# Turning a down projection's first output tiles earlier, and adding the norm's squares on VectorE

## The diff under test

- In the sixth product (t1) the output tiles 0 to 3 are turned two at a time after its second and third strip, no longer one at a time after strips three to six; they are added to x, and their operands made, correspondingly earlier.
- The operand of the seventh product (b22, the last quadrant) is read and rounded during the fifth product, both lots, and the mixes that it needs come earlier.
- The squares of tiles 0 to 3 are made in the sixth and seventh product, into a buffer of their own, where the tiles 4 to 7 of a_hi come later; VectorE adds them during the seventh product. It also adds those of tiles 4 to 7, and the weighted ones. GpSimd adds none after a down projection and still clears acc and acc2.
- TensorE turns the last four tiles three matmuls earlier in the following two strips, after the first of the two at k 1.
- The norm's steps: before the second block the sums come after k 4 of their strip, no longer k 1, and the spread after k 4, no longer k 3. After layer 0's down projection the variance and one weight split move into the loop that makes kv, the spread moves from k 6 of one strip to k 1 of the next, and the first memory scores move from k 3 to k 6 there.

```diff
@@ -210,8 +210,8 @@
     a_at = first_row + KT * ROW
     f_hi = at("f_hi", [P, KT, S], R32, g0 + 16 * ROW)
     f_lo = at("f_lo", [P, KT, S], R32, g0 + 24 * ROW)
-    sq_down = at("sq_down", [P, 2, S], F32, g0 + 28 * ROW)
-    sq2 = at("sq2", [P, 2, S], F32, g0 + 30 * ROW)
+    sq_first = at("sq_first", [P, 2, 2, S], F32, a_at + 4 * ROW)
+    sq_rest = at("sq_rest", [P, 2, 2, S], F32, g0 + 28 * ROW)
     g_all = at("g_all", [P, 2 * PLAIN + PRODS, S], F32, g0)
     g_alt = at("g_alt", [P, 2 * PLAIN + PRODS, S], R32, g0)
     g_raw_a, g_raw = g_all[:, 0:PLAIN], g_all[:, 2 * PLAIN:]
@@ -250,9 +250,9 @@
     t43_hi = [at("t43_hi0", [P, 2, S], R32, p_at - 4 * ROW), at("t43_hi1", [P, 2, S], R32, w_at + 4 * ROW)]
     t43_lo = [at("t43_lo0", [P, 2, S], R32, p_at - 2 * ROW), at("t43_lo1", [P, 2, S], R32, w_at + 10 * ROW)]
 
-    def squares_in(v):
-
-        return sq_down if v in (V_MIX1, V_LAST) else sq
+    def squares_in(v, k, weighted=0):
+
+        return sq if v not in (V_MIX1, V_LAST) else (sq_first if k < KT // 2 else sq_rest)[:, weighted]
 
     def plain_bank(m, up):
 
@@ -309,7 +309,9 @@
     TWO_BANKS = (4, 5)
     DOWN_BANK = {"b11": 4, "t4": 6, "t3": 2, "t2": 0, "b21": 4, "t1": 0, "b22": 2}
     MIXED_OF = {"t3": "s3", "t2": "s2", "t1": "s1", "b22": "s4"}
-    MADE_AT = {1: (2, 4), 2: (2, 4), 3: (3, 4), 4: (1, 2), 5: (2, 3), 6: (2, 3)}
+    MADE_AT = {(0, 2): (1, 0), (0, 4): (1, 1), (1, 2): (2, 0), (1, 4): (2, 1), (2, 3): (3, 0), (2, 4): (3, 1),
+               (3, 1): (4, 0), (3, 2): (4, 1), (4, 2): (5, 0), (4, 3): (5, 1), (4, 4): (6, 0), (4, 5): (6, 1)}
+    SQUARED_AT = [(5, 4), (5, 5), (6, 0), (6, 1)]
     DOWN_TURNS = (4, 5, 6, 7, 0, 1, 6, 7)
     y_hi = at("y_hi", [P, KT, S], R32, g0)
     y_lo = at("y_lo", [P, KT, S], R32, g0 + 16 * K1)
@@ -831,10 +833,10 @@
             def squares(v, cols=S):
 
                 clear(v)
-                for k in range(KT):
+                for k in range(0 if v == V_MIX1 else KT):
                     pool.wait_ge(sq_ready, KT * v + k + 1)
                     pool.wait_ge(acc_ready, SQUARES * v + 1 + k)
-                    pool.tensor_tensor(acc[:, 0:cols], acc[:, 0:cols], squares_in(v)[:, k % 2, 0:cols],
+                    pool.tensor_tensor(acc[:, 0:cols], acc[:, 0:cols], squares_in(v, k)[:, k % 2, 0:cols],
                                        ALU.add).then_inc(acc_ready, 1)
 
             def power(v, tiles=TB):
@@ -890,13 +892,6 @@
 
             clear(V_LAST)
             pool.memset(acc2[:], 0.0).then_inc(acc2_ready, 1)
-            for k in range(KT):
-                pool.wait_ge(sq_ready, KT * V_LAST + k + 1)
-                pool.wait_ge(acc_ready, SQUARES * V_LAST + 1 + k)
-                pool.tensor_tensor(acc[:], acc[:], sq_down[:, k % 2, :], ALU.add).then_inc(acc_ready, 1)
-                pool.wait_ge(sq2_ready, k + 1)
-                pool.wait_ge(acc2_ready, k + 1)
-                pool.tensor_tensor(acc2[:], acc2[:], sq2[:, k % 2, :], ALU.add).then_inc(acc2_ready, 1)
             power(V_LAST)
             pool.wait_ge(norm_var, V_PRE + 1)
             pool.tensor_tensor(rs2[:], var[:], half[:], ALU.pow).then_inc(norm_pow, 1)
@@ -960,7 +955,7 @@
                         act.wait_ge(acc_ready, SQUARES * v)
                 if not first:
                     act.wait_ge(acc_ready, k + SQUARES * v)
-                act.activation(squares_in(v)[:, slot, 0:cols], src, ACT.Square).then_inc(sq_ready, 1)
+                act.activation(squares_in(v, k)[:, slot, 0:cols], src, ACT.Square).then_inc(sq_ready, 1)
 
             def operand(k, g):
                 dst = f_hi if g in (G_FFN0, G_FFN1) else a_hi
@@ -977,11 +972,6 @@
                 if isinstance(k, int):
                     operand(k, g)
                 square(v, k, slot, x[:, k, :], first=first)
-                if v == V_LAST:
-                    if not first:
-                        act.wait_ge(acc2_ready, k)
-                    act.activation(sq2[:, slot, :], x[:, k, :], ACT.Square,
-                                   scale=gains[:, G_FINAL, bass.ds(k, 1)]).then_inc(sq2_ready, 1)
                 if not isinstance(k, int):
                     operand(k, g)
 
@@ -1266,7 +1256,7 @@
                     act.activation(dst, raw[:, n % RAW, 0:KT * P], ACT.Copy).then_inc(w_hi_ready, 1)
 
                 def rounded(i, lot):
-                    if i:
+                    if 0 < i < 6:
                         act.wait_ge(blk_done, n0 + DOWN_FIRST[i - 1])
                     if DOWN_ORDER[i] in MIXED_OF:
                         act.wait_ge(mix_ready, mixes(layer, MIXED_OF[DOWN_ORDER[i]] + "+" * lot))
@@ -1289,7 +1279,7 @@
                     if v == V_LAST:
                         if not first:
                             act.wait_ge(acc2_ready, m)
-                        act.activation(sq2[:, slot, :], x[:, m, :], ACT.Square,
+                        act.activation(squares_in(v, m, 1)[:, slot, :], x[:, m, :], ACT.Square,
                                        scale=gains[:, G_FINAL, m:m + 1]).then_inc(sq2_ready, 1)
 
                 weights(1)
@@ -1311,21 +1301,23 @@
                         copied(c22[:], ps[:, 0:2, :], 6, down_out)
                     if s and s + 3 < DOWN:
                         weights(s + 3)
-                    if i + 1 < len(DOWN_ORDER) and at in MADE_AT[i + 1]:
-                        rounded(i + 1, MADE_AT[i + 1].index(at))
-                    if i == 5 and at == 5:
-                        turned_operand(0)
-                    if i == 6:
-                        if at < 3:
-                            turned_operand(at + 1)
-                        if at < 4:
-                            squares(at, at % 2, first=at < 2)
-                        if at in (4, 5, 6):
-                            following(n0 + DOWN + at - 4)
-                for m in range(4, KT):
+                    if (i, at) in MADE_AT:
+                        rounded(*MADE_AT[i, at])
+                    if i == 5 and at in (3, 4):
+                        turned_operand(2 * at - 6)
+                        turned_operand(2 * at - 5)
+                    if (i, at) in SQUARED_AT:
+                        squares(SQUARED_AT.index((i, at)), at % 2, first=i == 5)
+                    if i == 6 and at in (4, 5, 6):
+                        following(n0 + DOWN + at - 4)
+                act.wait_ge(acc_ready, SQUARES * v + 1 + KT // 2)
+                if v == V_LAST:
+                    act.wait_ge(acc2_ready, 1 + KT // 2)
+                for m in (4, 6):
                     turned_operand(m)
-                for m in range(4, KT):
-                    squares(m, m % 2)
+                    turned_operand(m + 1)
+                    squares(m, 0)
+                    squares(m + 1, 1)
 
             out_phase(N_OUT0, V_FFN0, G_FFN0)
             ffn(0, N_FFN0, V_FFN0, out_index(N_FFN0), N_FFN0 // RAW)
@@ -1335,6 +1327,8 @@
 
             act.wait_ge(lin_read, out_index(N_QM1))
             for k in range(KT):
+                if k == KT // 2:
+                    split(N_KV0 + 1, KT * P)
                 act.activation(kv_hi[:, k, :], x[:, k, :], ACT.Copy, scale=gains[:, G_KV, k:k + 1])\
                     .then_inc(kv_hi_ready, 1)
 
@@ -1367,9 +1361,9 @@
                     mem_evac(1, MEM_AT[1][n - 2], 0)
                 if n - 1 in SW_AT:
                     sw_evac(SW_AT[n - 1], 0)
-                if n > N_QM1 + 1:
+                if n > N_KV0:
                     split(n + 1, late_width(n + 1))
-                if n == N_QM1 + 2:
+                if n == N_KV0:
                     spread(V_MIX1, rstd[:])
                 if n - 2 in MEM_AT[1]:
                     mem_evac(1, MEM_AT[1][n - 2], 1)
@@ -2050,6 +2044,17 @@
                 def turned_operand(m):
                     operand(m, g, count + m + 1)
 
+                def square_added(m):
+                    v = V_LAST if layer else V_MIX1
+                    dve.wait_ge(sq_ready, KT * v + m + 1)
+                    dve.wait_ge(acc_ready, SQUARES * v + 1 + m)
+                    dve.tensor_tensor(acc[:], acc[:], squares_in(v, m)[:, m % 2, :], ALU.add).then_inc(acc_ready, 1)
+                    if layer:
+                        dve.wait_ge(sq2_ready, m + 1)
+                        dve.wait_ge(acc2_ready, m + 1)
+                        dve.tensor_tensor(acc2[:], acc2[:], squares_in(v, m, 1)[:, m % 2, :], ALU.add)\
+                            .then_inc(acc2_ready, 1)
+
                 def added(m):
                     dve.wait_ge(down_turn, KT * layer + m + 1)
                     dve.tensor_tensor(x[:, m, :], x[:, m, :], ps[:, DOWN_TURNS[m], :], ALU.add).then_inc(lin_read, 1)
@@ -2078,32 +2083,37 @@
                         first_mix(1)
                     if i == 2 and at in (1, 2):
                         second_mix(at - 1)
-                    if i + 1 < len(DOWN_ORDER) and at in MADE_AT[i + 1]:
-                        left(i + 1, MADE_AT[i + 1].index(at))
+                    if (i, at) in MADE_AT:
```

(60 more changed lines are left out.)

## The computation

```python
def rmsnorm(x, g):
    y = x * lax.rsqrt(jnp.mean(x * x, axis=-1, keepdims=True) + EPS)
    return y * g

for i in range(2):
    if i == 1:
        k, v = jnp.split(rmsnorm(x, kv_norm) @ w_kv, 2, axis=-1)
    h = rmsnorm(x, norm_mix[i])
    ...  # projections, mixing over tokens (layer 1: window attention), attention to mem
    x = x + jnp.concatenate([y_tok, y_mem], axis=-1) @ w_out
    h = rmsnorm(x, norm_ffn[i])
    x = x + (silu(h @ w_gate[i]) * (h @ w_up[i])) @ w_down[i]
x = rmsnorm(x, final_norm)
# second block
h = rms_norm(x, norm_pre)
proj = h @ w_in
...
x = x + rms_norm(merged @ w_out, norm_post)
```

## The kernel as it stood

| what | value |
|---|---|
| median of 3 runs | 1576.41 us (1575.86 to 1578.1) |
| the profiled execution's own time | 1577.52 us |
| its span | 1575.7 us |
| granted TensorE clock, mean | 0.995 |
| TensorE busy (matmul) | 1556.8 us, 99% |
| VectorE, ScalarE, GpSimd busy | 1149.6, 784.6, 153.3 us |

### One profiled run, no edit

One profiled execution on the slowest core, in us unless ns is written; L12 is line 12 of the kernel. 1 busy time (PEld: TensorE's weight loads), 2 busy tenths in 40 slices (PEclk: granted clock), 3 DMA queues, 4 the chain that ended last, 5 costly groups with the idle time before them and its releaser, 6 DMA issues.

```text
span 1575.7 us, 23261 instructions
## 1 busy us (share of the span) xinstructions
PE 1556.8 (99%) x8424; PEld 1295.0 (82%) x8424; DVE 1149.6 (73%) x1639; ACT 784.6 (50%) x1330; POOL 153.3 (10%) x145
## 2 busy tenths in 40 slices
PE   9999999999999999999999999989999999999998
PEld 7877888999988766778899988867777778888887
DVE  7666678888798766767889879867666657556566
ACT  6333334666666635644556666642455642233334
POOL 2000210000000200030000000064111112000000
PEclk9999999999999999999999999989999999999999
DMA  6522389973366531138999846544121121332344
GB/s 227 148 80 81 101 272 272 247 203 102 99 220 201 113 96 46 39 111 317 260 246 281 195 154 207 169 145 165 54 68 54 41 60 41 88 107 93 94 130 151
DMA packets 66418, 227.58 MB, mean 144 GB/s; under 512 B 7035, under 2 KB 10332, under 8 KB 62044
## 3 DMA queue, kind: packets, MB, share of 16 engines
q1 hardware_dynamic: 61264, 169.77, 34.1%
q0 software_dynamic: 4288, 54.53, 13.6%
q10 hardware_dynamic: 780, 2.13, 0.5%
HBM read 224.01 MB, written 56.92 MB: 178 GB/s over the span
## 4 chain that ended last, share of the span: by engine, by line
PE 84%; issue 8%; DVE 4%; DMA 3%; POOL 1%; ACT 1%; DVEq 0%; POOLq 0%; SPq 0%; ACTq 0%
PE ps L2676 15%; PE ps L2678 15%; PE ps L2677 15%; PE ps L2899 4%; PE ps L2898 4%; PE ps L2897 4%; PE ps L2905 3%; DMA raw<-w 3%; PE ps L3011 2%; PE ps L3013 2%; PE ps L3014 2%; PE ps L2907 2%; PE ps L3277 1%; PE ps L3299 1%; PE ps L3265 1%
## 5 line engine op out<-in xcount | busy, mean ns | idle before, releaser
L954 ACT ACTIVATE w_hi<-raw 128x1024 fp32r<-128x1024 f32 (+3 forms) x148 | 146.0, 987 | 239.1 <-PE ps L2678 213.2
L2676 PE MATMUL ps<-a_hi,w_hi 128*128 128x512 f32 x592 | 239.8, 405 | 1.3 <-DVE w_lo L1601 0.8
L1601 DVE TENSOR_TENSOR w_lo<-raw,w_hi 128x1024 fp32r<-128x1024 f32 (+3 forms) x148 | 180.6, 1220 | 74.9 <-ACT w_hi L954 74.2
L2678 PE MATMUL ps<-a_hi,w_lo 128*128 128x512 f32 x592 | 231.3, 391 | 0.0
L2677 PE MATMUL ps<-a_lo,w_hi 128*128 128x512 f32 x592 | 230.8, 390 | 0.0
L2676 PEld LDWEIGHTS ps<-a_hi,w_hi 128*128 128x128 f32 x592 | 111.2, 188 | 31.9 <-issue 7.8
L2678 PEld LDWEIGHTS ps<-a_hi,w_lo 128*128 128x128 f32 x592 | 111.1, 188 | 24.3
L2677 PEld LDWEIGHTS ps<-a_lo,w_hi 128*128 128x128 f32 x592 | 111.4, 188 | 20.4
L1636 DVE TENSOR_TENSOR tmp<-ps,rstd 128x512 f32<-128x512 f32 x57 | 39.1, 690 | 77.2 <-PE ps L2678 70.6
L2897 PE MATMUL ps<-plain_ops,b_hi 128*128 128x256 f32 x256 | 72.6, 284 | 0.0
L2898 PE MATMUL ps<-mixed_both,t_hi 128*128 128x256 f32 x256 | 72.6, 283 | 0.0
(11 more groups left out here) (562 smaller groups left out, 4180.2 us busy)
## 6 DMA issues: line engine op xcount, KB each, us to landing
raw<-w SPq DMA_DIRECT2D x134, 512.0 KB, 4.8
down_sums<-w_down POOLq DMA_DIRECT2D x12, 2816.0 KB, 13.6
raw<-w8b SPq DMA_DIRECT2D x62, 512.0 KB, 3.6
raw<-down_sums SPq DMA_DIRECT2D x40, 512.0 KB, 4.2
raw<-w_down SPq DMA_DIRECT2D x26, 512.0 KB, 4.1
down_sums<-down_sums POOLq DMA_DIRECT2D x4, 2816.0 KB, 19.4
w<-cmp_w SPq DMA_DIRECT2D x2, 2048.0 KB, 9.9
raw<-out_sums SPq DMA_DIRECT2D x8, 512.0 KB, 3.6
```

The lines of the kernel that those rows point to most:

```text
L954: act.activation(w_hi[:, slot, 0:w], raw[:, raw_slot, 0:w], ACT.Copy)\
L1601: dve.tensor_tensor(w_lo[:, slot, 0:w], raw[:, raw_slot, 0:w], w_hi[:, slot, 0:w].bitcast(F32), ALU.subtract).then_inc(w_lo_ready, 1)
L2676: pe.matmul(o, wh, a_h, start=start and at == 0, stop=False)
L2678: ins = pe.matmul(o, wl, a_h, start=False, stop=stop and at == kt - 1)
```

## A guess before measuring

TensorE was taken to set the end almost everywhere, its span being work plus waits. 8.3 us after the second down projection plus 2 us around the first gave about 10.5 us off 1576.4: 1566.0 us, range 1562.0 to 1570.5.

## Measured

The kernel now needs 0.82% less time.

The changed kernel takes 1563.73 us (median of four runs, 1562.29 to 1564.62); the kernel before took 1576.18 us beside it. The ratio is 0.9918 with a 95% interval of 0.99 to 0.9935: 12.4 us less, faster by 0.8%. The time lies inside the forecast range.

A forecast was written before the change was run, and what follows sets the result against it.

The forecast's parts named there:

- the clock loss: After the second down projection: TensorE's 0.71 clock for 12 us costs up to 3.5 us; nearly all would go.
- The sums asked for three k tiles (2 us) later: After the second down projection: asking later helps shrink the 5.1 us wait to under 0.5 us; no separate size given.
- Around layer 0's down projection: After the first down projection: 3.2 us saved, 2.3 us given back, clock loss perhaps staying; 1 to 2.5 us gained.
- the wait for kv_lo: After the first down projection: ScalarE begins kv_hi earlier, leaving 0.6 us of TensorE's 1.6 us wait.
- the fifth kv tile: After the first down projection: 0.4 us of new wait there.
- the wait for the diagonal: After the first down projection: nothing left of TensorE's 2.6 us wait.
- The scores at k 6: Layer 0's first memory scores: one k tile (0.7 us) covers 3.6 us; wait 2.9 us, was 0.6; 2.3 us given back.
- The way to slower: Fifth product: VectorE late with w_lo, TensorE waits some microseconds per layer, clock falls, 1581 us; chance of slower 0.03.

The follow-up runs named there:

- The repeated profile: The whole change run once more, nothing altered, against the kernel before on the same chip: 1563.79 us, ratio 0.9924.
- the adder alone: Kernel before with VectorE adding the squares and weighted squares after both down projections, no tile turned earlier, no norm step moved: 1563.89 us, ratio 0.9923.
- everything but the adder: Changed kernel with GpSimd adding the squares again after both down projections, the other parts kept: 1569.65 us, ratio 0.9956 against the kernel before.

## Review

### Why the prediction was right, and which of its sizes were off

- **The main cause of the measured outcome is who adds the squares after the second down projection.** The kernel before with VectorE adding them there, and nothing else changed, took 1564.99 us against 1576.08 us, which is 11.1 of the change's 12.4 us; with VectorE adding after both down projections it took 1563.89 us, as good as the whole change at 1563.73 us. How the 11.1 us divide between the quicker add itself, ScalarE's squares and VectorE's splits, which no longer wait for GpSimd or share with it, no run separates. GpSimd took 1.3 to 1.8 us for an add of 128x512 values, mostly; VectorE starts them 0.60 us apart. The page GPSIMD Engine Reference of the Trainium skill (Engine selection) gives elementwise work on a tile to VectorE and calls GpSimd about 2x slower for two inputs; this trace agrees, with 1.28 against 0.68 us.
- **After the second down projection TensorE's wait of 5.1 us for GpSimd's last squares would nearly go, and the clock loss with it: 8.3 us.** Right in kind; the size was 9.5 us. The wait was 5.05 us. The low clock cost more than the window behind the wait had shown, because the sixteen small matmuls of the sums were slow too: 3.43 us before, 1.70 us after. The first matmuls behind them gained about 2.4 us: from 1059.23 to 1064.49 us they started 0.43 us apart in the kernel before, and with VectorE adding, and nothing else changed, 0.23 us apart. That kernel was 8.3 us ahead at the first of them and 10.7 us at the last.
- **The sums asked for three k tiles (2 us) later would help.** That step missed as a part of the gain. With that place and the spread's moved, and nothing else, the kernel took 1573.87 us, 1.7 us less with an interval that reaches no change, and a wait of 3.07 us and the low clock stayed. With the adder on VectorE the sums had no wait at all even after k 1. It is cover that the faster adder makes needless.
- **Not forecast: 1.3 us ahead of the two strips behind the second down projection.** TensorE waited 1.03 us for w_lo there in the kernel before, and VectorE, which makes it, had worked without a pause: beside GpSimd its two splits for these strips took 4.54 us, and with VectorE as the adder, and nothing else changed, they took 2.36 us and the wait was gone. The waits for w_lo and for the squares had one cause. (The wait was gone too with the earlier squares but GpSimd still adding, as the adds of the first tiles then ended ahead of those splits.) The forecast read GpSimd only as a slow adder, not as a brake on its neighbour.
- **Around layer 0's down projection 1 to 2.5 us would be gained.** By the times it is about 1.3 us: the whole change gained 12.4 us, VectorE as the adder after the second down projection alone 11.1 us, with intervals that overlap. The first profile of the change shows 4.0 us at the strip behind the first memory scores (566.77 us before), but with nothing changed in this stretch that strip started at 565.05 us in another execution, which leaves 2.3 us. The repeated profile has the same lead there, of which about 1.3 us goes again in the next 3 us at a low clock, which leaves 1.0 us. By terms: the wait for kv_lo, the keys' and values' operand, went from 1.6 to 0.7 us (forecast 0.6), no new wait came at the fifth kv tile (forecast 0.4), the wait for the diagonal went from 2.6 to 0 us (forecast 0; it was 1.0 us in two other executions of the unchanged stretch), and the wait for w_lo from 0.6 to 2.7 us (forecast 2.9). The granted clock of this stretch was 0.95 before, 1.00 in the first profile of the change and 0.95 in the repeat; the term of 1 to 2.5 us had left both open, so it did not forecast the clock.
- **The scores at k 6 would give back 2.3 us.** The first memory scores were moved from k 3 to k 6 of their strip, which leaves one k tile to cover the work behind them. The step was right: the wait for w_lo grew by 2.1 us. With the scores put back to k 3 in the changed kernel it was 0.6 us, with 0.7 us for qm, the scaled queries, beside it, so the late place costs 1.4 us of wait net. The kernel then took 1562.27 us, not clear of noise.
- **The way to slower, VectorE late with w_lo in the fifth product, did not come.** TensorE has no wait for w_lo in either down projection after the change.
- The parts were summed as if they were independent. They are not: the adder alone gained 11.7 us, everything but the adder 5.9 us (1569.65 us), and together 12.4 us. The total came out within 2 us of the forecast in part by luck: by the times the second place was worth 11.1 us where 8.3 us were forecast, and what came beyond it 1.3 us where 2 us were, so a term that was too low and one that was too high pulled against each other.

### What to carry to other kernels

Ask of a short chain at a seam (square, add, sum over partitions) which engine ends last, and what that engine slows while it works: moving the adds to the faster engine also freed ScalarE's squares, which waited for acc, and VectorE's own splits. A wait of TensorE is to be priced with the matmuls behind it at the low clock, the small ones too: here 5.05 us of wait cost 9.5 us. When several remedies for one wait are put in together, the strongest alone may be worth nearly all of them, and one of the others may cost: here the scores' later place added 1.4 us of wait, though the times do not set it apart from noise. And compare a stretch with more than one execution of the unchanged code before its gain is put down to a change: here 1.7 of 4.0 us were there without it.

### What was not expected of the hardware

- VectorE's operation with two inputs in SBUF on 128x512 values took 1.78 us beside GpSimd's adds and 0.69 us without them, 2.6 times as long. The addition of a PSUM tile to x took 0.68 us either way, beside GpSimd as well. The lines are VectorE's groups from 1018 to 1036 us, in the kernel before and then in the changed one (line, operation, shapes, count, busy us, mean ns):

```profile
L2007 DVE TENSOR_TENSOR last_lo<-raw,last_hi 128x512 fp32r<-128x512 f32 x2 | 3.6, 1778 | 0.0
L2055 DVE TENSOR_TENSOR x<-x,ps 128x512 f32<-128x512 f32 x3 | 2.0, 678 | 0.0
```

```profile
L2001 DVE TENSOR_TENSOR last_lo<-raw,last_hi 128x512 fp32r<-128x512 f32 x2 | 1.4, 694 | 2.6 <-ACT last_hi L1250 2.6
L2060 DVE TENSOR_TENSOR x<-x,ps 128x512 f32<-128x512 f32 x3 | 2.0, 681 | 0.8 <-PE ps L2994 0.8
```

  The page GPSIMD Engine Reference of the Trainium skill (Specifications) says that GpSimd's SBUF interfaces are shared with VectorE, with contention for instructions with two SBUF inputs. These lines agree, in what is slowed and in what is not.
- The add was slow on the other side too: GpSimd's adds took 1.3 us alone and 1.7 to 2.3 us beside VectorE's.
- The same wait is not always followed by the same clock. After 2.68 us of wait, and the same work ahead of it, one execution went on at a granted 1.00 in the window from 562 to 568 us and another at 0.72, with its first matmuls 0.43 us apart and not 0.23 us. That was a difference of about 1.3 us between two executions of one kernel. And with only 0.84 and 0.17 us of wait ahead of and among the sixteen small matmuls of the sums, the kernel with everything but the new adder still went on at 1.2 GHz, a granted 0.50 from 1056.4 to 1062 us.
- Where the low clock falls decides what it costs. Behind the 1.6 us wait for kv_lo, with 1.0 us of wait still to come, it only shortened that later wait. When it fell behind the wait for the diagonal, which had then taken 2.6 us, the same code was through 1.7 us later.
